# The opening of a transformer stack reordered into chunks, with the shift vectors summed on TensorE

**Trace summary.** One profiled execution on the slowest core, in us unless ns is written; L12 is line 12 of the kernel. 1 busy time (PEld: TensorE's weight loads), 2 busy tenths in 40 slices (PEclk: granted clock), 3 DMA queues, 4 the chain that ended last, 5 costly groups with the idle time before them and its releaser, 6 DMA issues.

```text
span 2891.3 us, 62076 instructions
## 1 busy us (share of the span) xinstructions
PE 2773.0 (96%) x24764; PEld 2694.4 (93%) x24764; DVE 2299.2 (80%) x3694; ACT 1494.5 (52%) x2523; POOL 458.6 (16%) x455
## 2 busy tenths in 40 slices
PE   5999989999999999999999999999999999999999
PEld 5999978999999998789999998899987999999898
DVE  7999766679978786666898898899889789777664
ACT  3435655564454475454545446644776644544642
POOL 0015012010110210200103112202038101102101
PEclk9999999999999999999999999999999999999999
DMA  8996403359967652135687785489431589576354
GB/s 338 350 360 214 159 10 125 137 184 337 365 223 290 234 175 82 67 109 183 252 335 265 301 327 181 143 322 356 163 109 60 185 299 343 216 270 231 124 191 138
DMA packets 173177, 632.52 MB, mean 219 GB/s; under 512 B 19216, under 2 KB 19600, under 8 KB 172560
## 3 DMA queue, kind: packets, MB, share of 16 engines
q1 hardware_dynamic: 124128, 450.82, 43.1%
q10 hardware_dynamic: 48816, 178.41, 17.0%
HBM read 628.10 MB, written 1.05 MB: 218 GB/s over the span
## 4 chain that ended last, share of the span: by engine, by line
PE 79%; DVE 11%; ACT 6%; issue 2%; DMA 2%; POOL 1%; ACTq 0%; DVEq 0%; SPq 0%; POOLq 0%
PE psum L608 23%; PE psum L609 23%; PE psum L610 23%; DVE w_lo L578 4%; DVE xl L2760 2%; DVE qkv L1474 1%; ACT w_hi L566 1%; DMA raw<-stream_dram 1%; DMA ada_w<-ada_dram 1%; PE psum L1855 1%; ACT h_hi L1122 1%; PE psum L635 1%; ACT tmp L1123 1%; PE psum L620 0%; PE psum L636 0%
## 5 line engine op out<-in xcount | busy, mean ns | idle before, releaser
L608 PE MATMUL psum<-h_hi,w_hi 128*128 128x256 f32 (+1 forms) x4464 | 1252.8, 281 | 5.4 <-DVE w_lo L578 1.8
L609 PE MATMUL psum<-h_hi,w_lo 128*128 128x256 f32 (+1 forms) x4464 | 1245.2, 279 | 0.0
L610 PE MATMUL psum<-h_lo,w_hi 128*128 128x256 f32 (+1 forms) x4464 | 1244.7, 279 | 0.0
L578 DVE TENSOR_TENSOR w_lo<-raw,w_hi 128x1024 fp32r<-128x1024 f32 x852 | 1088.4, 1281 | 149.6 <-ACT w_hi L566 148.8
L566 ACT ACTIVATE w_hi<-raw 128x1024 fp32r<-128x1024 f32 x852 | 875.8, 1055 | 369.6 <-DMA raw<-stream_dram 181.4
L608 PEld LDWEIGHTS psum<-h_hi,w_hi 128*128 128x128 f32 x4464 | 839.2, 188 | 15.0 <-DVE h_lo L1222 6.1
L609 PEld LDWEIGHTS psum<-h_hi,w_lo 128*128 128x128 f32 x4464 | 839.7, 188 | 0.6 <-issue 0.5
L610 PEld LDWEIGHTS psum<-h_lo,w_hi 128*128 128x128 f32 x4464 | 838.5, 188 | 0.0
L609 PE MATMUL psum<-u_hi,w_lo 128*128 128x256 f32 x1584 | 441.1, 278 | 0.0
L610 PE MATMUL psum<-u_lo,w_hi 128*128 128x256 f32 x1584 | 440.7, 278 | 0.0
L608 PE MATMUL psum<-u_hi,w_hi 128*128 128x256 f32 x1584 | 440.4, 278 | 0.0
(11 more groups left out here) (458 smaller groups left out, 3577.9 us busy)
## 6 DMA issues: line engine op xcount, KB each, us to landing
raw<-stream_dram SPq DMA_DIRECT2D x852, 512.0 KB, 4.2
ada_w<-ada_dram ACTq DMA_DIRECT2D x328, 512.0 KB, 5.2
tmp<-c_dram ACTq DMA_DIRECT2D x8, 512.0 KB, 3.3
x<-x_dram SPq DMA_DIRECT2D x1, 1024.0 KB, 10.0
ctx_x<-ctx_dram ACTq DMA_DIRECT2D x1, 1024.0 KB, 4.8
means<-means_dram ACTq DMA_DIRECT2D x1, 1024.0 KB, 4.8
out_dram<-tmp SPq DMA_DIRECT2D x4, 256.0 KB, 2.1
const<-const_dram SPq DMA_DIRECT2D x1, 785.0 KB, 13.6
```

Of the source, the lines that this page charges most:

```text
L578: p.nc.vector.tensor_tensor(p.w_lo[:, slot].rearrange("p k m -> p (k m)"), p.raw[:, slot], p.w_hi[:, slot].rearrange("p k m -> p (k m)").b ...
L608: mm(out, p.w_hi[:, slot, k], hi, start=start, stop=False, skip_group_check=skip)
L609: mm(out, p.w_lo[:, slot, k], hi, start=False, stop=False, skip_group_check=skip)
L610: return mm(out, p.w_hi[:, slot, k], lo, start=False, stop=stop, skip_group_check=skip)
```

**Starting point.**

| what | value |
| --- | --- |
| median time, 3 runs | 2881.22 us (2881.21 to 2897.48) |
| profiled execution, time | 2893.09 us |
| profiled execution, span | 2891.3 us |
| TensorE matmuls busy | 2773.0 us (96%) |
| VectorE busy | 2299.2 us (80%) |
| ScalarE busy | 1494.5 us (52%) |
| GpSimd busy | 458.6 us (16%) |
| DMA, mean over the span | 219 GB/s |

**Reference program.**

```python
cond = jax.nn.silu(c)                                  # (1, 1024)
mod = cond @ ada_w[l] + ada_b[l]                       # 9 vectors of 1,024
sh1, sc1, g1, ... = jnp.split(mod, 9, axis=-1)
h = rms_norm(x, norm_ffn1[l]) * (1.0 + sc1[:, None]) + sh1[:, None]
x = x + 0.5 * (1.0 + g1)[:, None] * ((silu(h @ w1) * (h @ w3)) @ w2)   # w1, w3: 1024 x 2816
```

**Patch.** The sixteen opening tiles of the modulation matrix are laid out anew: even tiles hold scale columns (dotted on VectorE as before), odd tiles hold shift weights as eight 128 x 128 blocks, which TensorE multiplies by the column form of the conditioning vector (`c_col`). Pairs of tiles are loaded in order of use by SyncE, and the weight units are placed between them. ScalarE finishes each chunk's scale and shift as soon as its pair is summed. GpSimd multiplies x by the inverse length; ScalarE makes the shifted chunk twice (rounded, and in full), VectorE the low part. TensorE multiplies the first four units chunk by chunk between the shift sums. The existing `by_length` is called for the first norm, too:

```diff
-    for c in range(SLOTS):
-        if c == len(HEAD_SPLITS):
-            sp.wait_ge(p.sem["ada_summed"], ADA_HEAD - 3)
+    load(0, 0)
+    load(0, 1)
+    for m in range(2, KD):
+        sp.wait_ge(p.sem["mod_prep"], m)
+        for s in (2 * m, 2 * m + 1):
+            sp.dma_start(p.ada_w[:, s % ADA_SLOTS], p.dram["ada"][s]).then_inc(p.sem[f"ada_full_{s % ADA_SLOTS}"], 16)
+        if m in (3, 4):
+            load(0, m - 1)
+    sp.wait_ge(p.sem["mod_prep"], KD)
+    for c in range(HEAD_UNITS, SLOTS):
         load(0, c)
...
-def head_scalar(p, act, st, first):
-    act.wait_ge(p.sem["head_row_full"], 16)
-    p.nc.scalar.activation(p.head_row[:], p.head_row[:], ACT.Silu).then_inc(p.sem["head_row_ready"], 1)
-    for s in range(st.ada_n):
-        ada_load(p, act, s + ADA_SLOTS)
-        if s == 10:
-            act.wait_ge(p.sem["tables_loaded"], 16)
-            root_scalar(p, act, first)
-        if s in HEAD_SPLITS:
-            split_hi(p, act, HEAD_SPLITS.index(s))
-
-
-def head_vector(p, dve, st, first):
+def head_scalar(p, act, norm):
+    a, f, prep = norm.at, p.nc.scalar.activation, norm.prep
+    gain, shift = prep.par(p, "gain"), prep.par(p, "ada_b")
+
+    def modulation(m):
+        act.wait_ge(p.sem["mod_prep"], 1)
+        act.wait_ge(p.sem["ada_summed"], 2 * m + 1)
+        one = slice(m, m + 1)
+        f(p.mod_a[:, 0, one], p.ada_raw[:, KD + m : KD + m + 1], ACT.Identity, scale=gain[:, one], bias=p.mod[:, 1, one]).then_inc(
+            p.sem["ada_summed"], 1)
+        act.wait_ge(p.sem["sums_done"], m + 1)
+        f(p.mod[:, 0, one], p.psum[:, 6 + m % 2, one], ACT.Identity, bias=shift[:, one]).then_inc(p.sem["mod_prep"], 1)
+
+    def shifted(m):
+        act.wait_ge(p.sem["scaled"], a("scaled") + m + 1)
+        act.wait_ge(p.sem["mod_prep"], m + 2)
+        by, plus = p.mod_a[:, 0, m : m + 1], p.mod[:, 0, m : m + 1]
+        f(p.h_hi[:, m], p.tmp[:, m], ACT.Identity, scale=by, bias=plus)
+        f(p.tmp[:, m], p.tmp[:, m], ACT.Identity, scale=by, bias=plus).then_inc(p.sem["h_rounded"], 1)
+
+    act.wait_ge(p.sem["head_row_full"], 48)
+    f(p.head_row[:], p.head_row[:], ACT.Silu)
+    f(p.c_col[:], p.c_col[:], ACT.Silu).then_inc(p.sem["head_row_ready"], 1)
+    modulation(0)
+    modulation(1)
+    split_hi(p, act, 0)
+    modulation(2)
+    act.wait_ge(p.sem["tables_loaded"], 16)
+    root_scalar(p, act, norm)
+    split_hi(p, act, 1)
+    act.wait_ge(p.sem["rinv_ready"], a("rinv_ready") + 1)
+    f(p.length[:, 0:T], p.psum[:, 3, 0:T], ACT.Copy).then_inc(p.sem["root_ready"], 1)
+    modulation(3)
+    shifted(0)
+    shifted(1)
+    split_hi(p, act, 2)
+    modulation(4)
+    shifted(2)
+    shifted(3)
+    modulation(5)
+    split_hi(p, act, 3)
+    shifted(4)
+    modulation(6)
+    shifted(5)
+    modulation(7)
+    shifted(6)
+    shifted(7)
+    for s in range(ADA_HEAD, ADA_HEAD + ADA_SLOTS):
+        ada_load(p, act, s)
+    for s in range(HEAD_UNITS, AHEAD + 2):
+        split_hi(p, act, s)
+
+
+def head_vector(p, dve, norm):
+    a, v, prep = norm.at, p.nc.vector, norm.prep
+
+    def dot(m):
+        slot = 2 * m % ADA_SLOTS
+        dve.wait_ge(p.sem[f"ada_full_{slot}"], 16 * (2 * m // ADA_SLOTS + 1))
+        v.tensor_tensor_reduce(
+            p.ada_w[:, slot], p.ada_w[:, slot], p.head_row[:], 1.0, 0.0, ALU.mult, ALU.add, p.ada_raw[:, KD + m : KD + m + 1]
+        ).then_inc(p.sem["ada_summed"], 1)
+
+    def low(m):
+        dve.wait_ge(p.sem["h_rounded"], a("h_rounded") + m + 1)
+        v.tensor_tensor(p.h_lo[:, m], p.tmp[:, m], p.h_hi[:, m].bitcast(F32), ALU.subtract).then_inc(p.sem["h_ready"], 1)
+
     dve.wait_ge(p.sem["head_row_ready"], 1)
-    for s in range(st.ada_n):
-        ada_dot(p, dve, s, p.head_row[:])
-        if s == 5:
-            dve.wait_ge(p.sem["loaded"], p.n_loads)
-            last_square(p, dve, first)
-        if s == 12:
-            root_vector(p, dve, first)
-        if s in HEAD_SPLITS:
-            split_lo(p, dve, HEAD_SPLITS.index(s))
+    dot(0)
+    v.scalar_tensor_tensor(
+        p.mod[:, 1], prep.par(p, "ada_b")[:, KD : 2 * KD], 1.0, prep.par(p, "gain")[:, 0:KD], ALU.add, ALU.mult
+    ).then_inc(p.sem["mod_prep"], 1)
+    dot(1)
+    dot(2)
+    dve.wait_ge(p.sem["loaded"], p.n_loads)
+    last_square(p, dve, norm)
+    split_lo(p, dve, 0)
+    dot(3)
+    root_vector(p, dve, norm)
+    split_lo(p, dve, 1)
+    dot(4)
+    dot(5)
+    low(0)
+    low(1)
+    split_lo(p, dve, 2)
+    dot(6)
+    low(2)
+    low(3)
+    split_lo(p, dve, 3)
+    dot(7)
+    for m in range(4, KD):
+        low(m)
+    for s in range(HEAD_UNITS, AHEAD + 2):
+        split_lo(p, dve, s)
+
+
+def head_tensor(p, pe, norm):
+    a, mm = norm.at, p.nc.tensor.matmul
+
+    def shift(m):
+        slot = (2 * m + 1) % ADA_SLOTS
+        pe.wait_ge(p.sem[f"ada_full_{slot}"], 16 * ((2 * m + 1) // ADA_SLOTS + 1))
+        if m >= 2:
+            pe.wait_ge(p.sem["mod_prep"], m)
+        for k in range(KD):
+            ins = mm(p.psum[:, 6 + m % 2, m : m + 1], p.ada_w[:, slot, k * P : k * P + P], p.c_col[:, k : k + 1],
+                     start=k == 0, stop=k == KD - 1)
+        ins.then_inc(p.sem["sums_done"], 1)
+
+    def chunk(pair, k):
+        if k == 0:
+            pe.wait_ge(p.sem["lo_ready"], 2 * pair + 2)
+        pe.wait_ge(p.sem["h_ready"], a("h_ready") + k + 1)
+        for b in range(2):
+            ins = three_pass(p, p.psum[:, pair, b * T : b * T + T], 2 * pair + b, k, p.h_hi[:, k], p.h_lo[:, k],
+                             k == 0 and not b, k == UNIT - 1, skip=True)
+            if k == UNIT - 1:
+                ins.then_inc(p.sem["unit_done"], 1)
+
+    pe.wait_ge(p.sem["head_row_ready"], 1)
+    for m in range(3):
+        shift(m)
+    norm_sum(p, pe, norm, 2)
+    shift(3)
+    norm_row(p, pe, norm, 3)
+    shift(4)
+    chunk(0, 0)
+    shift(5)
+    chunk(0, 1)
+    chunk(0, 2)
+    shift(6)
+    chunk(0, 3)
+    chunk(0, 4)
+    shift(7)
+    chunk(0, 5)
+    for k in range(6):
+        chunk(1, k)
+    for k in (6, 7):
+        chunk(0, k)
+        chunk(1, k)
...
+    if st.opening:
+        by_length(p, pool, st)
...
-        first_pair(p, pe, st, [p.psum[:, 0]])
-        for c in range(1, 4):
+        for c in range(HEAD_UNITS // 2, 4):
...
-        loads = [(p.par1[:], dram["par1"]), (p.x[:], dram["x"])]
+        loads = [(p.x[:], dram["x"])]
...
-            sp.dma_start(p.head_row[:], dram["c"][0]).then_inc(p.sem["head_row_full"], 16)
+            for to, src in ((p.head_row[:], dram["c"][0]), (p.c_col[:], dram["c_col"]), (p.par1[:], dram["par1"])):
+                sp.dma_start(to, src).then_inc(p.sem["head_row_full"], 16)
...
+            head_tensor(p, pe, first)
...
+    shift, scale = f("ada_w")[0][:, :D], f("ada_w")[0][:, D : 2 * D]
+    ada[0 : 2 * KD : 2] = ada_tiles(scale)
+    ada[1 : 2 * KD : 2] = tiles(shift).transpose(1, 2, 0, 3).reshape(KD, P, D)
```

More of the change, by code:

```diff
@@ L28 @@
 SQ_STEPS = 2 * (KD - 1) - 1
-HEAD_SPLITS = (9, 11, 13)
+HEAD_UNITS = 4
 PAD = 4
@@ L267, in __init__ @@
         self.tail = None
+        self.opening = False
         self.act_squares = False
@@ L299, in signals @@
     if kind == "prep":
-        n = dict(mod_prep=st.n_vec + 2 * st.folds)
+        n = dict(mod_prep=1 + KD if st.opening else st.n_vec + 2 * st.folds)
     if kind == "head":
-        n = dict(head_row_full=16, head_row_ready=1)
+        n = dict(head_row_full=48, head_row_ready=1, sums_done=KD)
     if kind == "norm":
         n = dict(sq_ready=SQ_STEPS if st.gathered else KD - 1, last_sq=1, sum_done=1, norm_step=1, root_ready=1, rinv_ready=1, scaled=KD, h_rounded=0 if st.whole else KD, h_ready=KD)
+        if st.opening:
+            n |= dict(root_ready=2)
         if st.aside:
@@ L380, in __init__ @@
         self.ada_raw = sb("ada_raw", [P, self.n_ada])
+        self.c_col = sb("c_col", [P, KD])
         self.x = sb("x", [P, KD, T])
@@ L790, in norm_tensor @@
 def norm_tensor(p, pe, st):
-    if st.folds or st.aside:
+    if st.folds or st.aside or st.opening:
         return
@@ L890, in norm_scalar @@
 def norm_scalar(p, act, st):
-    if st.aside:
+    if st.aside or st.opening:
         return
@@ L895, in norm_scalar @@
     a = st.at
-    if st.unit0:
-        split_hi(p, act, st.unit0 + AHEAD)
-        root_scalar(p, act, st)
+    split_hi(p, act, st.unit0 + AHEAD)
+    root_scalar(p, act, st)
     if st.whole:
@@ L905, in norm_scalar @@
         ).then_inc(p.sem["h_rounded"], 1)
-    for s in range(AHEAD + 1 if st.unit0 else len(HEAD_SPLITS), AHEAD + 2):
-        split_hi(p, act, st.unit0 + s)
+    split_hi(p, act, st.unit0 + AHEAD + 1)
 def lead(p, dve, st):
@@ L926, in norm_vector @@
     nc, a, x = p.nc, st.at, st.x(p)
-    if not st.unit0:
-        prep_vector(p, dve, st.prep)
[L929 to L937, removed]
+    last_square(p, dve, st)
+    if st.prepped:
+        split_lo(p, dve, st.behind.unit0 + AHEAD + 1)
+    if not st.led:
+        split_lo(p, dve, st.unit0 + AHEAD)
+    if not st.led and not st.prepped:
```

(13 more changed lines are left out.)

**Estimate beforehand.** The first normalised chunk's arrival was taken to bound the opening, TensorE everything after. Sums 0 and 1 to 18.5 us, three rounds to 43 to 48, then 7.8 us: about 51 against 56.3 us; 2881.2 - 5 = 2876 us, range 2867 to 2884.

**Outcome.** Slower: a run takes 2.9% more time than it did.

| what | before | after |
| --- | --- | --- |
| median time | 2881.22 us (2877.38 to 2897.48, 4 runs) | 2960.17 us (2955.89 to 2964.03, 4 runs) |
| ratio | 1 | 1.0286 (95% interval 1.0252 to 1.0320) |
| profiled execution, time and span | 2893.09 and 2891.3 us | 2955.89 and 2954.0 us |

What follows compares the result with a forecast made beforehand.

Steps and rivals of the forecast that it cites:

- nothing later should move: After the opening: TensorE runs without a gap (127.00 us of 127.00), so only microseconds saved before that change the total.
- The forecast of the opening: First four units: they end at about 51 us against 56.3 us before, 5 us gained.
- A sum of one shift tile on TensorE: Opening: eight full-precision matmuls per sum, about 4 us at the measured pace, perhaps 2 us once TensorE is quick.
- The way to the other side: Opening: TensorE, waiting between sums, stays slow; sums of 4 us, chunks of 1.3 us, units end about 61 us, 2886 us.
- Queueing behind the norm: Opening: a wait counted inside each round of 8 to 10 us, without a figure of its own.
- a round of 8 to 10 us: Opening, three times: 1 MB landing (4 to 5 us), sum (2 to 4 us), ScalarE's turn and queueing.
- two sums of 4 us from 12.2 us: Opening: x lands at 12.2 us, so shift sums 0 and 1 end at about 18.5 us.
- a last sum at 43 to 48 us: Opening: three rounds after the first two sums bring the last shift sum to 43 to 48 us.
- 7.8 us of matmuls: End of the opening: eleven chunks of six matmuls remain after the last sum, 11 x 0.71 us.
- the mark: Kernel before: the second pair of units, 48 matmuls from 50.60 us, ends at about 56.3 us, the time to beat.
- The round trips of the loads: Opening: each later pair of tiles waits for ScalarE to finish the pair two before; 1 MB lands in 4 to 5 us.

**Why the prediction was wrong.**

The forecast was 2876 us, 5 us faster than before; 2960.17 us was measured, a ratio of 1.0286 (1.0252 to 1.0320) to the kernel before. Slower by over 1% had been given a chance of 0.02.

- **The step that failed is "nothing later should move".** The prediction took every microsecond outside the first 56 us as given, since TensorE ran without a gap there, and so put the change's effect on the rest at nothing. TensorE still ran without a gap, but more slowly: 336 matmuls in 40 us where it had 342 or 355, that is 0.120 us each instead of 0.118 or 0.113 us. The main cause is the new tensor `c_col`, whose 32 bytes a partition are allocated between the weights and the activations. The kernel before with 32 unused bytes in that place and no other change took 2944.49 us against 2868.76 us, 75.7 us more, at the same 0.120 us; the changed kernel with `c_col` laid elsewhere ran at 0.113 and 0.118 us again and was only 17.8 us slower than the kernel before (2886.52 against 2868.76 us).
- **It is the distance between the weights and what lies behind them.** With 64 unused bytes between them the kernel before took 2926.38 us against 2868.76 us; with the same 64 bytes ahead of the weights, so that both moved together and the activations started at the same bytes, it took 2879.79 us against 2878.76 us on another chip. That TensorE's own two reads, of the weight tile and of the moving chunk, get in each other's way is the likeliest reading: the pace stays at 0.120 us whether VectorE is busy 37.69 or 22.06 us of 40. That reading is argued and not shown; no run took one of the two reads away, and the units as loaded and the modulation tiles lie on the weights' side of the gap, too. The Trainium skill, "SBUF — State Buffer", section "Operand start alignment", allows any start that is a multiple of the element size and says that this is about legality and that its runs timed nothing; here such a legal move cost 2.7%.
- **The forecast of the opening was wrong as well, in sign.** A sum of one shift tile on TensorE was put at 4 us, and at 2 us once TensorE was quick; six sums on the chain took 3.20 to 3.57 us each, and none was quick. TensorE worked from 13.3 us, and its weight matmuls still stepped 0.21 us apart at 50 us; the first at 0.12 us came at about 63 us. The way to the other side that the prediction named was this slow pace, but as a result of waiting; TensorE was busy for 25.04 of the 29.9 us from 13.3 us to the first weight matmul. The granted clock in the rows is 1.00 in both stretches up to 80 us and does not show the slow pace; with seven eighths of each shift sum left out, 24 matmuls at 0.21 us behind a pause came with a granted clock of 0.50 (68.34 to 73.60 us). By the Trainium skill, "TensorE: Matmul & The Clock Gate", section "Back-to-back issue gap", 256 columns would step 256/1.2 = 213 ns apart at the lower of the clock's two levels, an estimate from that page; the rows' 0.21 us agree.
- **A wait had no price of its own, and the sum took the early end.** "Queueing behind the norm" stood in a round of 8 to 10 us without a figure; the sum of squares, which had been spread along GpSimd's squares, now ran in one piece of 6.83 us between the shift sums. The working was also too early by its own terms: two sums of 4 us from 12.2 us end at 20.2 us and not at 18.5 us (they ended at 20.3 us), and a last sum at 43 to 48 us with 7.8 us of matmuls behind it gives 51 to 56 us, of which 51 us was taken. The last sum ended at about 60 us and the four units at 69.4 us, where 56.3 us was the mark; even the named way to the other side had only 61 us. At 80 us the kernel was about 140 matmuls, 16 us, behind, in line with the 17.8 us of the kernel with `c_col` moved.
- **The round trips of the loads were overrated.** The landing of a pair of tiles was put at 4 to 5 us in each of three rounds; two loads of 4.00 and 3.34 us lay on the chain. With seven eighths of the shift sums left out, and all loads and waits kept, the four units ended at 51.2 us, 18 us earlier. Yet TensorE then stopped for 10.03 us, as the conditioning row of the next stage had been queued behind other loads and took 15.63 us to land, and by the matmuls started up to 80 us only about 7 of the 18 us were kept. A quicker opening would have needed that load earlier, which the prediction did not see.

What stays open: why the kernel before changes between 0.118 and 0.113 us from stage to stage. The addresses alone do not fix it: from 120 to 160 us the kernel before has 342 matmuls, and the changed kernel with `c_col` laid elsewhere, with the same addresses, 355. Open is also why 128 unused bytes between weights and activations brought both paces back and still cost 0.98% (0.36% to 1.60%), with few stages at 0.113 us; one trace of each kernel does not part placement from that change of pace. No run tells the law behind the distance.

**What to carry to other kernels.**

A small new tensor need not be free in a kernel bound by matmuls (32 unused bytes a partition cost 75.7 us here): lay it behind or over the others, and compare the start addresses of weights and moving operands in the two builds before crediting a change in pace to the algorithm. Compare the number of matmuls in a fixed stretch, far from the change, in both traces; busy shares of 97% against 96% hide it. Full-precision matmuls of one column are not cheap: eight took 3.2 to 3.6 us here, two instructions each, or 0.20 to 0.22 us an instruction, where a matmul of 256 columns took 0.21 us at the same slow pace. So work moved there from VectorE must be priced at that, and at the slow pace if the engine has not been at its quick one just before.

**What the runs showed of the hardware that was not expected.**

- Where TensorE never stops, matmuls of 128 x 128 weights with 256 columns step at one of four paces in the stretches read, at a granted clock of 1.00: 0.113, 0.118, 0.119 and 0.120 us. With no extra bytes, or 128, between weights and activations the first two occur; with 64 the third; with 32 the fourth.
- By the Trainium skill, "TensorE: Matmul & The Clock Gate", section "Back-to-back issue gap", a matmul of 256 columns alone would step at 256/2.4 + 2.5 = 109 ns, an estimate from that page; the rows lie 4 to 11 ns above it, and it does not tell of the operands' placement.
- For 30 us from 13.3 us on TensorE was busy for most of the time (25.04 us) with matmuls of one column and of 128 columns, and did not leave the slow pace. In the kernel before, matmuls of 256 columns ran from 43.03 us on and stepped 0.12 us apart from 47.2 us; in the kernel after, such matmuls began at 43.22 us, broken by three more shift sums, and stepped 0.12 us apart only from 62.98 us, in the run behind the last sum.
